# Three special steps in five input pairs, with two weight sums of each formed by adding transfers

## The diff under test

Pairs 0 to 4 get special steps at 3, 4 and 5 of their eight (before: 2 and 5 in pair 0, 3 and 5 in pairs 1 to 4); pairs 5 and 6 keep two. A third set of input sums is formed in the second chunk of v. In steps 3 and 4 of these pairs the first two blocks of the weight sums come by transfer: the queue of SyncE writes the unit's last block twice into `w_sum`, then GpSimd's queue adds the first and third blocks to it from memory. VectorE waits for that and forms the other two sums itself. The sums of step 5 stay wholly with VectorE. The last block of such a unit is no longer loaded into `raw`.

```diff
-GROUPS_IN = (1, 4)
-SUM_AT_IN = [(2, 5)] + [(3, 5)] * 4 + [(2, 5)] * 2
-ORDER_IN = [(0, 2, 1, 3, 5, 4, 6, 7) if at[0] == 2 else (0, 2, 3, 1, 5, 4, 6, 7) for at in SUM_AT_IN]
+GROUPS_IN = (1, 4, 6)
+SUM_AT_IN = [(3, 4, 5)] * 5 + [(2, 5)] * 2
+ORDER_IN = [(0, 2, 1, 3, 5, 4, 6, 7) if len(at) == 2 else (0, 2, 3, 1, 4, 6, 5, 7) for at in SUM_AT_IN]
...
+BY_DMA = [3 * p + k for p in range(5) for k in range(2)]
...
+            copies = {SUM_UNITS[i]: i for i in BY_DMA}
             for u in range(RING, UNITS):
                 sp.wait_ge(w_rest, FIRST_PIECE[u - RING] + 2)
-                sp.dma_start(raw[:, u % RING, :], stream[u]).then_inc(raw_landed[u % RING], 16)
+                if u + 3 in copies:
+                    i = copies[u + 3]
+                    if i < 2:
+                        sp.wait_ge(small_t, 1)
+                        sp.wait_ge(sumsq, 2)
+                    else:
+                        sp.wait_ge(w_rest, FIRST_PIECE[SUM_UNITS[i - 2]] + 4)
+                    both = w_sums(i)[:, 0:PIECE].rearrange("p (b c) -> p b c", b=2)
+                    last_block = stream[u + 3][:, 3 * CW:4 * CW].unsqueeze(1).to_broadcast([P, 2, CW])
+                    sp.dma_start(both, last_block).then_inc(w_copied[i % 2], 16)
+                width = 3 * CW if u in copies else 4 * CW
+                sp.dma_start(raw[:, u % RING, 0:width], stream[u][:, 0:width]).then_inc(raw_landed[u % RING], 16)
...
+            for i in BY_DMA:
+                pool.wait_ge(w_copied[i % 2], 16 * (1 + sum(n < i and n % 2 == i % 2 for n in BY_DMA)))
+                both = w_sums(i)[:, 0:PIECE].rearrange("p (b c) -> p b c", b=2)
+                first_and_third = stream[SUM_UNITS[i]].rearrange("p (b c) -> p b c", b=4)[:, 0:3:2, :]
+                pool.dma_start(both, first_and_third, accum_op=ADD).then_inc(w_added[i % 2], 16)
...
-                V.tensor_tensor(s[:, 0:2, :], b[:, 0:3:2, :], b[:, 3, :].unsqueeze(1).to_broadcast([P, 2, CW]),
-                                ADD).then_inc(w_summed, 1)
-                dve.wait_ge(w_summed, 2 * i + 1)
+                if i in BY_DMA:
+                    dve.wait_ge(w_added[i % 2], 16 * (1 + sum(n < i and n % 2 == i % 2 for n in BY_DMA)))
+                    dve.sem_inc(w_summed, 1)
+                else:
+                    V.tensor_tensor(s[:, 0:2, :], b[:, 0:3:2, :], b[:, 3, :].unsqueeze(1).to_broadcast([P, 2, CW]),
+                                    ADD).then_inc(w_summed, 1)
+                    dve.wait_ge(w_summed, 2 * i + 1)
...
+                    elif j == 3:
+                        round_x_sums(2)
...
+                if i == 1 and j == 1:
+                    sum_x(2)
+                if i == 1 and j == 5:
+                    rest_of_x_sums(2)
```

More of the change, by code:

```diff
@@ L51 @@
 SUM_UNITS = _sum_units()
-SUMS_IN = 2 * PAIRS_IN
+SUMS_IN = sum(len(at) for at in SUM_AT_IN)
+SUMS_VO = sum(len(at) for at in SUM_AT_IN[:5])
+BY_DMA = [3 * p + k for p in range(5) for k in range(2)]
 def _pieces():
@@ L202, in build @@
         xs_lo = place("xs_lo", [P, 2, 4, P], f32r, 148.25)
+        xs_hi_3 = place("xs_hi_3", [P, 4, P], f32r, 176.25)
+        xs_lo_3 = place("xs_lo_3", [P, 4, P], f32r, 178.25)
+        xs_his = [xs_hi[:, 0], xs_hi[:, 1], xs_hi_3]
+        xs_los = [xs_lo[:, 0], xs_lo[:, 1], xs_lo_3]
         joined = place("joined", [P, 4, CW], f32, 152.25)
@@ L339, in w_sums @@
         def w_sums(i):
-            if i < 2 * 5:
+            if i < SUMS_VO:
                 return w_sum_vo[:, i % 2, :]
@@ L439, in build @@
         w_summed = sem("w_summed")
+        w_copied = [sem(f"w_copied{i}") for i in range(2)]
+        w_added = [sem(f"w_added{i}") for i in range(2)]
         ms_summed = sem("ms_summed")
@@ L814, in pair_in @@
                         i = at.index(step)
-                        sum_step(kt, whole, mixed, a_hi, a_lo, xs_hi[:, i], xs_lo[:, i], i + 1, i == 0, i == len(at) - 1)
+                        sum_step(kt, whole, mixed, a_hi, a_lo, xs_his[i], xs_los[i], i + 1, i == 0, i == len(at) - 1)
                     elif step == STEPS - 1:
@@ L1320, in round_x_sums @@
                 act.wait_ge(ms_summed, i + 1)
-                A(xs_hi[:, i, :, :], xs[:, :, :], ACT.Copy).then_inc(ms_rounded, 1)
+                A(xs_his[i][:, :, :], xs[:, :, :], ACT.Copy).then_inc(ms_rounded, 1)
             def k_slot(j, i):
@@ L1394, in _, with v_slot @@
             for i in range(2):
-                pieces(slot=(lambda j: (conv_slot(j), exp_slot(j))) if i == 0 else lambda j: exp_slot(8 + j))
+                def v_slot(j):
+                    if i == 0:
+                        conv_slot(j)
+                    elif j == 3:
+                        round_x_sums(2)
+                    exp_slot(8 * i + j)
+                pieces(slot=v_slot)
                 for t, b in enumerate(banks()):
@@ L2021, in rest_of_x_sums @@
                 dve.wait_ge(ms_rounded, i + 1)
-                V.tensor_tensor(xs_lo[:, i, :, :], xs[:, :, :], xs_hi[:, i, :, :].bitcast(f32), SUB).then_inc(ms_rest, 1)
+                V.tensor_tensor(xs_los[i][:, :, :], xs[:, :, :], xs_his[i][:, :, :].bitcast(f32), SUB).then_inc(ms_rest, 1)
             def k_slot(j, i):
```

## What the kernel has to compute

```python
def hybrid_layer(x, ...):
    h = rms_norm(x, norm_g)
    proj = jnp.einsum('bsd,dn->bsn', h, w_in)
    (q_a, k_a, v_a, o_a, i_a, f_a, z_a, c_q, c_kv, k_r, z_b, g_a, g_b) = jnp.split(proj, offsets, axis=-1)
    ...
```

## Baseline

| | before |
|---|---|
| median of 3 runs | 2096.67 us |
| profiled execution, own time | 2096.84 us |
| its span | 2095.0 us |
| TensorE matmul busy | 2075.7 us (99%) |
| TensorE weight load busy | 1743.7 us (83%) |
| VectorE busy | 1451.5 us (69%) |
| ScalarE busy | 1120.5 us (53%) |
| GpSimd busy | 69.3 us (3%) |
| chain that ended last | TensorE 96%, VectorE 1%, ScalarE 1% |
| software DMA queue | 28.84 MB, 4.9% of 16 engines |
| memory read | 394.69 MB |

### One profiled run, no edit

One profiled execution on the slowest core, in us unless ns is written; L12 is line 12 of the kernel. 1 busy time (PEld: TensorE's weight loads), 2 busy tenths in 40 slices (PEclk: granted clock), 3 DMA queues, 4 the chain that ended last, 5 costly groups with the idle time before them and its releaser, 6 DMA issues.

```text
span 2095.0 us, 25049 instructions
## 1 busy us (share of the span) xinstructions
PE 2075.7 (99%) x10006; PEld 1743.7 (83%) x10006; DVE 1451.5 (69%) x1892; ACT 1120.5 (53%) x1465; POOL 69.3 (3%) x84
## 2 busy tenths in 40 slices
PE   8999999999999999999999999999999999999998
PEld 6888888888888888888888888888888888888886
DVE  6877888875555786556554455566896896797794
ACT  6555555555444675554454454354564565465463
POOL 0000000000000020000000000000010000000000
PEclk9999999999999999999999999999999999999999
DMA  8545455565465544355755542455477477577564
GB/s 334 182 180 206 176 206 216 185 249 176 176 229 201 183 149 161 141 222 200 297 183 185 192 163 101 161 201 183 180 237 231 165 235 239 180 216 250 189 209 135
DMA packets 61909, 413.88 MB, mean 198 GB/s; under 512 B 7009, under 2 KB 7393, under 8 KB 14433
## 3 DMA queue, kind: packets, MB, share of 16 engines
q1 hardware_dynamic: 53568, 382.70, 50.9%
q0 software_dynamic: 7648, 28.84, 4.9%
q10 hardware_dynamic: 576, 0.73, 0.1%
HBM read 394.69 MB, written 8.39 MB: 192 GB/s over the span
## 4 chain that ended last, share of the span: by engine, by line
PE 96%; DVE 1%; ACT 1%; issue 1%; DMA 0%; POOLq 0%; POOL 0%; DVEq 0%; ACTq 0%
PE proj L646 15%; PE proj L648 15%; PE proj L647 15%; PE proj L1102 11%; PE proj L1106 6%; PE proj L742 4%; PE proj L743 4%; PE proj L744 4%; PE tbank L743 2%; PE tbank L742 2%; PE tbank L744 2%; PE tbank L605 2%; PE bank_a L742 1%; PE bank_a L744 1%; PE bank_a L743 1%; PE bank_b L743 1%
## 5 line engine op out<-in xcount | busy, mean ns | idle before, releaser
L1800 DVE TENSOR_TENSOR w_lo<-raw,w_hi 128x1024 fp32r<-128x1024 f32 x628 | 741.3, 1194 | 504.7 <-ACT w_hi L1213 497.8
L1213 ACT ACTIVATE w_hi<-raw 128x1024 fp32r<-128x1024 f32 x628 | 643.0, 1035 | 702.7 <-PE proj L648 462.9
L646 PE MATMUL proj<-w_hi,a_both 128*128 128x512 f32 x1280 | 512.7, 401 | 8.8 <-DVE a_both L1887 8.8
L648 PE MATMUL proj<-w_hi,a_both 128*128 128x512 f32 x1280 | 500.4, 391 | 0.0
L647 PE MATMUL proj<-w_lo,a_both 128*128 128x512 f32 x1280 | 499.2, 390 | 0.0
L646 PEld LDWEIGHTS proj<-w_hi,a_both 128*128 128x128 f32 x1280 | 241.1, 188 | 55.8 <-DVE a_both L1887 8.8
L648 PEld LDWEIGHTS proj<-w_hi,a_both 128*128 128x128 f32 x1280 | 240.7, 188 | 51.8
L647 PEld LDWEIGHTS proj<-w_lo,a_both 128*128 128x128 f32 x1280 | 241.2, 188 | 47.8
L1102 PE MATMUL proj<-a_both,w_hi 128*128 128x512 f32 x672 | 160.6, 391 | 0.3 <-DVE a_both L1846 0.3
L1102 PEld LDWEIGHTS proj<-a_both,w_hi 128*128 128x128 f32 x672 | 123.6, 188 | 24.5 <-DVE a_both L1846 0.5
L1800 DVE TENSOR_TENSOR w_lo_deep<-raw,w_hi_deep 128x1024 fp32r<-128x1024 f32 x86 | 98.2, 1163 | 44.7 <-ACT w_hi_deep L1213 44.6
(11 more groups left out here) (523 smaller groups left out, 3072.0 us busy)
## 6 DMA issues: line engine op xcount, KB each, us to landing
raw<-stream SPq DMA_DIRECT2D x358, 1024.0 KB, 4.8
nat<-stg POOLq DMA_DIRECT2D x35, 256.0 KB, 9.7
nat<-x SPq DMA_DIRECT2D x2, 1024.0 KB, 17.0
z_store<-z POOLq DMA_DIRECT2D x1, 2048.0 KB, 8.2
ga_store<-z POOLq DMA_DIRECT2D x1, 2048.0 KB, 12.4
gb_store<-z POOLq DMA_DIRECT2D x4, 512.0 KB, 7.4
yb<-z_store POOLq DMA_DIRECT2D x4, 512.0 KB, 9.3
ga<-ga_store POOLq DMA_DIRECT2D x1, 2048.0 KB, 8.1
```

What stands on the lines that cost most here:

```text
L646: nc.tensor.matmul(banks[t][:, :], ah, wh, start=first, stop=False)
L648: last = nc.tensor.matmul(banks[t][:, :], al, wh, start=False, stop=end)
L1213: A(hi_places[s][:, 0:width], src, ACT.Copy).then_inc(w_rounded, 1)
L1800: V.tensor_tensor(lo_places[s][:, 0:width], src, hi_places[s][:, 0:width].bitcast(f32), SUB).then_inc(w_rest, 1)
```

## On the chip

The kernel needs nearly the same time, 0.42% more.

The median goes from 2096.67 to 2105.93 us (5 runs); ratio 1.0042, 95% interval 1.0031 to 1.0054. The changed kernel is slower. The profiled execution's span goes from 2095.0 to 2103.5 us.

The account below looks back on a forecast made before the run. TensorE was taken to bound the input pairs. Each pair loses about 1.8 us where it lost 0.45 and gains 0.67: 0.6 us worse, times five, 3 us, on 2096.67; forecast 2099.5 us, range 2094.5 to 2107.

Parts of the forecast that it names:

- Within 0.2%: Whole kernel: time within 0.2% of the kernel before, 57%; faster by more 7%, slower by more 36%.
- adding transfers that land late: Steps 3 and 4: a late add would stop VectorE, then TensorE, for microseconds in each pair; upper end of range.
- the wait at step 4 in an ordinary pair: TensorE waiting for the second piece of step 4: grows from 0.45 to about 1.3 us.
- another 0.5 behind it: Step 4: third piece follows 1.15 us after the second, which keeps TensorE busy for 0.67; another 0.5 us wait.
- the dropped product: TensorE, third special step: three matmuls fewer, 0.67 us, in each of five pairs; 3.4 us at most.
- the adding transfers buy nothing: Steps 3 and 4: transfers take 1.22 us off VectorE where it has slack, so no time is gained.
- times five, 3 us: Pairs 0 to 4: each pair 0.6 us worse, times five, 3 us.
- The way to the other side: Step 4: ScalarE and VectorE work further ahead, wait doesn't grow, 15 matmuls come off whole, 2093.3 us; not slower.

## Afterwards

### Why the prediction was right in direction and range, and too small

The kernel was forecast 3 us slower at 2099.5 us, range 2094.5 to 2107; it came out at 2105.93 us, 9.3 us slower. "Within 0.2%" was held likeliest, at 57%, and it was slower by 0.42%, for which 36% stood. That 2105.93 still lies inside the range is luck: the upper end was set by adding transfers that land late, none did, and two costs without a term in the forecast filled that room.

**The main cause** is VectorE's own work between the first and the second piece (128x1024 and 128x512 cuts of the weights) of step 4, once steps 3 and 4 are both special, that is of 7 products in four pieces and not 8 in two. TensorE uses up the first piece in half the time, and the three pieces ahead of it in the ring of four, by which VectorE can be ahead, feed 15 matmuls and not 36 as those of plain steps: what VectorE then does before the second piece becomes a wait. Leaving 1.22 us of sums out of that place in five pairs (they are not formed in that run) brought the time from 2100.56 to 2094.22 us, and moving 2.28 us of unrelated work out of it in pair 0 brought it from 2105.93 to 2102.03 us. Behind a plain step the same place was harmless: in the kernel before, those 2.28 us stood between the first two pieces of pair 0's special step 5, behind plain step 4, and no weight load was late. From 120 to 430 us ScalarE's waits before it rounds a piece all end with a matmul of TensorE, the longest after 4.4 us; that a longer ring would spare the loss is not shown, since no run had one.

**What was right: the wait at step 4 in an ordinary pair.** The forecast was a wait that grows from 0.45 to about 1.3 us, another 0.5 behind it, 0.67 saved by the dropped product, in sum 0.6 us worse per pair. The trace has 1.39 and 0.55 us idle (0.04 of each is the usual gap), and pair 1 to pair 2 takes 43.14 us where it took 42.54: 0.60 us worse.

**What was right: the adding transfers buy nothing.** They spare VectorE 1.22 us in steps 3 and 4, where it waits for ScalarE and TensorE anyway. Without any of them the kernel took 2105.44 us, with the same waits (3.66 us in pair 0, 1.38 and 0.54 in pair 2). They are no cost either, though closer to one than forecast. The copy was put at about 5 us, and the add was judged by smaller ones of 256 KB that landed in 9.7; they landed in 6.4 and 13.6 (medians). In pair 2 the first add was issued at 233.26 us, 16 us before VectorE needed it and not 20; it took 13.3 us, so it landed near 246.6, and VectorE read it at 249.13. The weight loads beside the transfers landed in 8.4 us in place of 4.8 (medians from 184 to 360 us), still in time. Per-element adds in a transfer belong to GpSimd's queue, says the Trainium skill (DMA: Bandwidth & Descriptors, section "SWDGE vs HWDGE vs iDMA"); here the software queue grew from 28.84 to 34.08 MB, the ten adds.

**The step that failed: "times five, 3 us".** Pair 0 isn't like the others. Its steps were special at 2 and 5 before and it had no wait at step 4 to begin with. And a block of nine small operations, the rotation of the shared key, is tied to the first piece of step 3; the new order of the steps put it right behind the sums of step 5, between the two pieces of step 4. Its 2.28 us came on top of the 1.39: TensorE idled 3.67 us. Then its granted clock was at half, 1.2 GHz, to about 183 us, and eleven intervals between loads took 3.88 us (180.12 to 184.00) where eleven of 0.227 take 2.50; 1.08 of these 1.38 us are the clock's, the rest the wait for the third piece. Pair 0 so lost 3.63 + 1.38 - 0.67 = 4.3 us, not 0.6. With the rotation moved three pieces ahead the idle time was 1.39 us, the clock stayed up, the eleven intervals took 2.80 us and the kernel took 2102.03 us.

**The step that was missing: the third set of input sums.** The diff forms it on VectorE in the middle of the running maximum of the gates, and the forecast gave it no term. It delayed the row maxima, and TensorE waited 1.71 us for them where it had waited 0.35. With these sums formed some pieces earlier as well, the wait was 0.35 again and the kernel took 2100.56 us.

Together, by the trace: 1.36 (row maxima) + 4.3 (pair 0) + 4 x 0.60 (pairs 1 to 4) = 8.1 of the 8.5 us by which the span grew; 0.2 us more lay ahead of all this, near the start, where nothing was changed, and the last 0.2 are not accounted for.

**The way to the other side** that was named, that the wait at step 4 doesn't grow and the 15 matmuls come off whole, 2093.3 us, supposed that ScalarE and VectorE work further ahead. They don't; but the time nearly comes about once VectorE has less to do there: 2094.22 us, with a wait of 0.52 us left in each pair. That run leaves two of step 5's weight sums unformed, so it shows the price of the place, not a finished kernel.

### What to carry to other kernels

Where one engine feeds another through a short ring, look for the two pieces between which the consumer waits; only relief there counted here: 10 transfers took 1.22 us each off steps with slack, and the step that waited kept its sums. When a step is made cheaper for the consumer, look up everything the producer does in that stretch, and when steps are reordered, look for work pinned to a step's number: a move by three pieces was worth 3.4 us by the trace and 3.9 by the medians. A forecast for one repetition should be multiplied only after the first one has been looked at by itself.

### What the runs showed of the hardware

A wait cost more than its length. After idling 3.67 us TensorE had a granted clock of 0.50 until about 183 us, with loads 0.43 us apart in place of 0.227, and lost 1.08 us by it on top of the wait; after 1.39 us the clock stayed at 1.00 in every pair. The drop need not come with the restart: without the transfers the same wait, 3.66 us long, was followed by a clock of 1.00 from 180 to 181 us and of 0.50 from 182 to 184. The Trainium skill (TensorE: Matmul & The Clock Gate, section "What's actually happening") says that the throttled state is the default and activity releases it, at 1.2 and 2.4 GHz; this case's trace agrees: in the changed kernel the clock was 0.50 behind the idle stretch and 1.00 again from 184 us on.

An adding transfer of 512 KB from memory into the on-chip buffer landed in 13.6 us, a copy that wrote as much (one block of 256 KB, twice) in 6.4, a plain load of 1 MB in 4.8. Beside these transfers, from 184 to 360 us, the plain loads took 8.4 us (median) where they took 4.8 without them.
